# Linear attention's gate ahead of its chunks, the first pair's projections among them

**Trace summary.** One profiled execution on the slowest core, in us unless ns is written; L12 is line 12 of the kernel. 1 busy time (PEld: TensorE's weight loads), 2 busy tenths in 40 slices (PEclk: granted clock), 3 DMA queues, 4 the chain that ended last, 5 costly groups with the idle time before them and its releaser, 6 DMA issues.

```text
span 2106.6 us, 33344 instructions; the slowest of 8 cores (2074.2 to 2106.6 us)
## 1 busy us (share of the span) xinstructions
PE 1973.0 (94%) x12315; PEld 999.8 (47%) x12496; DVE 853.9 (41%) x1110; ACT 947.6 (45%) x1530; POOL 99.0 (5%) x109
## 2 busy tenths in 40 slices
PE   5998899999899999999989988999889999999998
PEld 2446455554344444444544563555434444444444
DVE  4556433327342035305574564332463410451065
ACT  7238355549430034215853473655683300440174
POOL 2000000000000000010020000000000000001000
PEclk9988899869999999999998788997899999999999
DMA  9820012541355555674457300125405555556623
GB/s 234 180 30 16 1 46 57 69 113 60 54 77 79 71 75 77 90 110 64 137 117 149 41 2 1 47 56 81 161 11 72 72 77 80 72 73 97 100 71 120
DMA packets 155932, 165.40 MB, mean 79 GB/s; under 512 B 55008, under 2 KB 141184, under 8 KB 155520
## 3 DMA queue, kind: packets, MB, share of 16 engines
q0 software_dynamic: 89584, 93.97, 32.1%
q1 hardware_dynamic: 66192, 69.30, 10.7%
HBM read 234.15 MB, written 23.07 MB: 122 GB/s over the span
## 4 chain that ended last, share of the span: by engine, by line
PE 79%; ACT 9%; issue 7%; DVE 3%; DMA 1%; ACTq 0%; DVEq 0%; POOL 0%; POOLq 0%
PE pp L321 36%; PE pp L686 21%; PE pp L529 5%; PE pp L559 5%; PE pp L548 4%; PE pp L583 3%; ACT junk L942 1%; DMA wbV<-w_in 1%; PE pp L629 1%; PE pp L590 1%; ACT ogg L854 1%; DVE orr L1196 1%; ACT orr L863 1%; DVE mixT L1200 1%; ACT ogg L852 1%
## 5 line engine op out<-in xcount | busy, mean ns | idle before, releaser
L1298 DVE SCALAR_TENSOR_TENSOR hidT<-pp,sqr 128x512 bf16<-128x512 f32 x256 | 175.4, 691 | 424.3 <-ACT sqr L978 423.9
L978 ACT ACTIVATE sqr<-pp 128x512 f32<-128x512 f32 x256 | 152.6, 597 | 262.0 <-PE pp L321 233.1
L321 PE MATMUL pp<-x2T,wbA 128*128 128x512 bf16 x1002 | 226.9, 384 | 17.5 <-DVE hidT L1298 15.2
L686 PE MATMUL pp<-wbB,hidT 128*128 128x512 bf16 x1004 | 223.2, 379 | 1.1
L686 PE MATMUL pp<-wbA,hidT 128*128 128x512 bf16 x1000 | 223.0, 379 | 1.3
L321 PE MATMUL pp<-x2T,wbB 128*128 128x512 bf16 x1006 | 222.7, 379 | 0.9
L995 ACT COPY fbuf<-pp 128x512 f32<-128x512 f32 x64 | 37.3, 582 | 388.3 <-PE pp L686 388.3
L904 ACT ACTIVATE ebf<-pp 128x1024 bf16<-128x1024 f32 (+1 forms) x120 | 121.1, 1009 | 146.9 <-PE pp L559 146.0
L321 PEld LDWEIGHTS pp<-x2T,wbA 128*128 128x128 bf16 x1024 | 101.0, 99 | 141.1 <-issue 23.9
L321 PEld LDWEIGHTS pp<-x2T,wbB 128*128 128x128 bf16 x1024 | 100.2, 98 | 120.8
L686 PEld LDWEIGHTS pp<-wbB,hidT 128*128 128x128 bf16 x1024 | 99.9, 98 | 120.0
(11 more groups left out here) (140 smaller groups left out, 2465.3 us busy)
## 6 DMA issues: line engine op xcount, KB each, us to landing
h<-x SPq DMA_DIRECT2D x32, 512.0 KB, 16.2
wbA<-w_mlp_in POOLq DMA_DIRECT2D x16, 1024.0 KB, 11.9
wbB<-w_mlp_in POOLq DMA_DIRECT2D x16, 1024.0 KB, 11.9
wbA<-w_mlp_out POOLq DMA_DIRECT2D x16, 1024.0 KB, 10.7
wbB<-w_mlp_out POOLq DMA_DIRECT2D x16, 1024.0 KB, 10.6
Vn<-v_natural SPq DMA_DIRECT2D x16, 768.0 KB, 7.1
h_between<-h SPq DMA_DIRECT2D x16, 512.0 KB, 2.6
h<-h_between SPq DMA_DIRECT2D x16, 512.0 KB, 13.2
```

Of the source, the lines that this page charges most:

```text
L321: ins = nc.tensor.matmul(ps, lhsT=lhs_list[i], rhs=rhs_list[i], start=(i == 0), stop=(i == n - 1))
L686: ins = nc.tensor.matmul(bank(OB[tt]), lhsT=hidT[:, blk * 8 + fc, tt * 128:(tt + 1) * 128], rhs=wb[:, fc, :], start=(blk == 0 and fc == 0) ...
L978: act_(out=sqr[:, q % 2, :], in_=bank(HB[q % 4]), func=AF.Square).then_inc(a_hsq, 1)
L1298: v.scalar_tensor_tensor(out=hidT[:, fb * 4 + q // 2, (q % 2) * 512:(q % 2 + 1) * 512], in0=bank(HB[q % 4]), scalar=0.0, in1=sqr[:, q % 2, ...
```

**Timings so far.**

| | before |
|---|---|
| median of 3 runs | 2109.55 us |
| profiled execution | 2107.92 us |
| span of its slowest core (core 4) | 2106.6 us |
| spans of the cores | 2074.2 to 2106.6 us |
| TensorE matmul busy | 1973.0 us, 94% |
| VectorE busy | 853.9 us, 41% |
| ScalarE busy | 947.6 us, 45% |
| mean granted TensorE clock, core 4 | 0.933 |
| stage of the chunks, layer 0 | 147.2 to 232.1 us |

**Task.**

```python
SEQ = 2048; D_MODEL = 1024; GLA_W = 512; GLA_HEADS = 4; GLA_DV = 128; GLA_DK = 64
for i in range(DEPTH):                      # DEPTH = 2
    xn = rmsnorm(h, pre_mix_g[i])
    proj = xn @ w_in[i]
    gq, gk, gv, gg, glr, dq, dk, dv = jnp.split(proj, IN_SPLITS, axis=-1)
    log_a = jax.nn.log_sigmoid((glr @ w_gla_a2[i] + b_gla_a[i]).astype(f32)) / GLA_TAU
    o_gla = gla_branch(gq, gk, gv, log_a)   # chunked: scores in a chunk, and a state from chunk to chunk
    o_gla = rmsnorm(o_gla, gla_norm_g[i]).reshape(B, S, GLA_W)
    o_gla = o_gla * jax.nn.silu(gg.astype(f32))          # the gate
    ...
    # for dil in (1, 4, 16): dilated_branch(qd, kd, vd, rel_bias, dil); joined by a softmax over their lse
    mix = jnp.concatenate([o_gla, o_dil], axis=-1).astype(h.dtype) @ w_out[i]
    h = h + rmsnorm(mix, post_mix_g[i])
    ...                                     # squared-ReLU MLP, then the gated layer input
```

**Modification.**

- The gate is made in 16 tiles of one head by 512 positions (stationary wbV, moving xnT) in place of 16 tiles of four heads by 128 positions. Tiles 0 to 12 lie in the steps in front, tiles 13 to 15 in the first three chunks. Its result, times the norm's gain, stays in a new tile sil over the place of h.
- The first pair's projections are split into 16 halves of four matmuls, which FIRST_AT puts into chunks 3 to 14. ScalarE copies its queries and VectorE its keys, into tiles of their own (q0T, k0T1, k0T4, k0T16).
- The matmul of the sums of squares is issued one chunk later, the last one behind the first logits. Outputs have three banks in place of two.
- Banks are given anew: decay has one bank for two, queries and keys together three for four, scores one for two; the turned keys of step 7 come in chunk 0.
- The load of Vn for pair 0 waits for chunk 12, and that for pair 1 for the last chunk and the first logits.

```diff
+FIRST_AT = [3, 4, 4, 5, 6, 6, 7, 8, 8, 9, 10, 10, 11, 12, 13, 14]
...
+    osq = nc.alloc_sbuf_tensor_at("osq", [128, 2, 512], F32, offset=nc.sbuf_base - 2 * D * 2)
...
+    sil = nc.alloc_sbuf_tensor_at("sil", [128, 4, 4, 512], F32, offset=h_base)
+    k0T16 = nc.alloc_sbuf_tensor_at("k0T16", [128, SEQ], BF16, offset=h_base + 32768)
...
+    LB = (4, 1, 3)
...
             def queries(u):
                 tg, pr = u // 2, u % 2
                 if u >= 2:
-                    nc.tensor.wait_ge(v_qg, 2 * (l * 8 + u - 1))
-                mm_acc(bank(2 + u % 2), [wbB[:, dc, pr * 128:(pr + 1) * 128] for dc in range(8)],
+                    nc.tensor.wait_ge(v_kd, l * 8 + u - 1)
+                mm_acc(bank(2 + (2 * u + 1) % 3), [wbB[:, dc, pr * 128:(pr + 1) * 128] for dc in range(8)],
...
+            def gate(i):
+                tg, hd = i // 4, i % 4
+                if i >= 2:
+                    nc.tensor.wait_ge(v_gate, l * 16 + i - 1)
+                elif i == 0:
+                    nc.tensor.wait_ge(d_wV, 16 * (2 * l + 2))
+                    nc.tensor.wait_ge(a_glr, l * 4 + 4)
+                mm_acc(bank(6 + i % 2), [wbV[:, dc, hd * 128:(hd + 1) * 128] for dc in range(8)],
+                       [xnT[:, dc, tg * 512:(tg + 1) * 512] for dc in range(8)]).then_inc(p_gg, 1)
             nc.tensor.wait_ge(d_wa2, 16 * (l + 1))
             decay(0)
-            decay(1)
             nc.tensor.wait_ge(d_wB, val_b(l, "qk"))
             for u in range(8):
                 queries(u)
                 if u == 0:
+                    decay(1)
                     nc.tensor.wait_ge(d_wA, val_a(l, "gv"))
                 values(2 * u)
+                if u >= 2:
+                    gate(2 * u - 3)
                 keys(u)
                 if u + 2 < 8:
                     decay(u + 2)
                 values(2 * u + 1)
+                if u >= 1:
+                    gate(2 * u - 2)
                 if u > 0:
                     keys_turned(u - 1)
-            keys_turned(7)
...
-            def gate(n):
-                k = l * 16 + n
-                if n >= 2:
-                    nc.tensor.wait_ge(v_gate, k - 1)
-                elif n == 0:
-                    nc.tensor.wait_ge(d_wV, 16 * (2 * l + 2))
-                    nc.tensor.wait_ge(v_gv, l * 16 + 16)
-                else:
-                    nc.tensor.wait_ge(v_kdn, l * 8 + 8)
-                for hd in range(4):
-                    ins = mm_acc(bank(6 + n % 2)[:, hd * 128:(hd + 1) * 128], [wbV[:, dc, hd * 128:(hd + 1) * 128] for dc in range(8)],
-                                 [xnT[:, dc, n * 128:(n + 1) * 128] for dc in range(8)])
-                ins.then_inc(p_gg, 1)
...
+                if n >= 3:
+                    nc.tensor.wait_ge(v_orn, k - 2)
+                elif n == 1:
+                    nc.tensor.wait_ge(v_kdn, l * 8 + 8)
...
-                    ob = bank(3 + n % 2)[:, hd * 128:(hd + 1) * 128]
+                    ob = bank(LB[n % 3])[:, hd * 128:(hd + 1) * 128]
...
+            def first_pair(i):
+                j = i // 2
+                if i == 0:
+                    nc.tensor.wait_ge(d_wA, val_a(l, "dq"))
+                    nc.tensor.wait_ge(v_gate, (l + 1) * 16)
+                elif i == 2:
+                    nc.tensor.wait_ge(d_wB, val_b(l, "dk"))
+                if i % 2 == 0 and j >= 2:
+                    if j % 2 == 0:
+                        nc.tensor.wait_ge(a_q0, l * 4 + j // 2)
+                    else:
+                        nc.tensor.wait_ge(v_k0, 3 * (l * 4 + j // 2))
+                for dc in range(4 * (i % 2), 4 * (i % 2) + 4):
+                    ins = nc.tensor.matmul(bank(6 + j % 2), lhsT=wbs[j % 2][:, dc, 0:128], rhs=xnT[:, dc, (j // 2) * 512:(j // 2 + 1) * 512],
+                                           start=(dc == 0), stop=(dc == 7), skip_group_check=True)
+                if i % 2 == 1:
+                    ins.then_inc(p_dqk, 1)
             scores(0)
-            gate(0)
             for n in range(16):
                 if n + 1 < 16:
                     scores(n + 1)
                 outputs(n)
-                if n + 1 < 16:
-                    gate(n + 1)
-                squares(n)
+                if n == 0:
+                    keys_turned(7)
+                if n < 3:
+                    gate(13 + n)
+                for i in range(16):
+                    if FIRST_AT[i] == n:
+                        first_pair(i)
+                if n > 0:
+                    squares(n - 1)
+        def last_squares(l):
+            nc.tensor.wait_ge(a_osq, l * 16 + 16)
+            nc.tensor.wait_ge(a_oln, l * 16 + 15)
+            nc.tensor.matmul(bank(2), lhsT=onesf[:, :], rhs=osq[:, 1, :], start=True, stop=True).then_inc(p_ssq, 1)
...
+                if pr == 0 and j == 0:
+                    nc.tensor.wait_ge(a_q0, (l + 1) * 4)
+                    nc.tensor.wait_ge(v_k0, (l + 1) * 12)
+                    nc.tensor.wait_ge(d_bias, 16 * (l + 1))
+                    nc.tensor.wait_ge(v_att, (l + 1) * 16)
+                    nc.tensor.wait_ge(v_orn, l * 16 + 14)
+                elif pr == 0 and j == 1:
+                    nc.tensor.wait_ge(a_oln, (l + 1) * 16)
+                    nc.tensor.wait_ge(v_orn, l * 16 + 15)
...
+                if pr == 0 and j == N16:
+                    nc.tensor.wait_ge(v_orn, (l + 1) * 16)
+                    nc.tensor.wait_ge(v_U, 30 * (l + 1))
...
-            for j in range(8):
-                project(0, j, range(8))
-            nc.tensor.wait_ge(v_gmix, (l + 1) * 16)
-            nc.tensor.wait_ge(d_bias, 16 * (l + 1))
             for pr in range(4):
                 for j in range(NDB):
                     logits(pr, j)
+                    if pr == 0 and j == 0:
+                        last_squares(l)
...
+            def gate(i):
+                k = l * 16 + i
+                tile = sil[:, i // 4, i % 4, :]
...
             softplus(0)
             for u in range(8):
                 if u + 1 < 8:
                     softplus(u + 1)
+                if u >= 2:
+                    gate(2 * u - 4)
                 decays(u)
+                if u >= 2:
+                    gate(2 * u - 3)
+            gate(12)
...
+            def first_queries(c):
+                nc.scalar.wait_ge(p_dqk, l * 32 + 2 * c + 1)
...
+                nc.scalar.mul(out=q0T[:, c * 512:(c + 1) * 512].rearrange("p (r b a) -> p r b a", b=4, r=4),
+                              in_=bank(6).rearrange("p (a b r) -> p r b a", b=4, r=4), mul=0.125).then_inc(a_q0, 1)
             for n in range(16):
                 if n + 1 < 16:
                     state(n + 1)
-                gate(n)
+                squares(n)
                 if n > 0:
                     root(n - 1)
-                squares(n)
+                if n < 3:
+                    gate(13 + n)
+                for c in range(4):
+                    if FIRST_AT[4 * c + 1] == n - 1:
+                        first_queries(c)
             root(15)
...
+            def gate(i):
+                k = l * 16 + i
+                nc.vector.wait_ge(a_gsg, k + 1)
+                v.scalar_tensor_tensor(out=sil[:, i // 4, i % 4, :], in0=bank(6 + i % 2), scalar=gng[:, l:l + 1], in1=sil[:, i // 4, i % 4, :],
+                                       op0=ALU.mult, op1=ALU.mult).then_inc(v_gate, 1)
             for u in range(8):
                 cumulated(u)
                 values(2 * u)
+                if u >= 2:
+                    gate(2 * u - 4)
                 queries(u)
                 values(2 * u + 1)
                 keys(u)
+                if u >= 2:
+                    gate(2 * u - 3)
                 if u > 0:
                     keys_turned(u - 1)
-            keys_turned(7)
+            gate(12)
...
+                v.tensor_tensor(out=orr[:, n % 2, :], in0=bank(LB[n % 3]), in1=orr[:, n % 2, :], op=ALU.mult).then_inc(v_orn, 1)
...
-                                in1=ogg[:, n % 2, :].rearrange("p (h q) -> p h q", q=128), op=ALU.mult).then_inc(v_gmix, 1)
+                                in1=sil[:, n // 4, :, (n % 4) * 128:(n % 4 + 1) * 128], op=ALU.mult).then_inc(v_gmix, 1)
...
+            def first_keys(c):
+                nc.vector.wait_ge(p_dqk, l * 32 + 2 * c + 2)
...
+                v.tensor_copy(out=k0T16[:, :].rearrange("p (s i) -> p s i", s=16)[:, :, 32 * c:32 * c + 32],
+                              in_=src.rearrange("p (a s) -> p s a", s=16)).then_inc(v_k0, 1)
+                v.tensor_copy(out=k0T1[:, tsl], in_=src).then_inc(v_k0, 1)
+                v.tensor_copy(out=k0T4[:, tsl].rearrange("p (r i) -> p r i", r=4),
+                              in_=src.rearrange("p (i r) -> p r i", r=4)).then_inc(v_k0, 1)
...
+                if n == 0:
+                    keys_turned(7)
                 if n > 0:
                     mix(n - 1)
+                if n < 3:
+                    gate(13 + n)
+                for c in range(4):
+                    if FIRST_AT[4 * c + 3] == n - 1:
```

(127 more changed lines are left out.)

59 lines of the change are left out of this document (26 added, 33 removed).

**Predicted.** TensorE bounds the front, a ring through the gate the chunks. Per layer 29 + 63 + 1 = 93 us against 104, 22 less in two layers, perhaps 3 more per layer: 2081 us, 1.4% faster, range 2058 to 2100.

**Outcome.** Run time went up by 0.65%.

| | before | changed |
|---|---|---|
| ratio of the executions, 95% interval | 1 | 1.0065 (1.0036 to 1.0095) |
| executions behind it | 2108.97 to 2111.23 us | 2123.45 and 2123.93 us |
| profiled execution, span of its slowest core | 2106.6 us (core 4) | 2122.4 us (core 6) |
| spans of the cores | 2074.2 to 2106.6 us | 2082.0 to 2122.4 us |
| TensorE matmul busy, slowest core | 1973.0 us | 1978.3 us |

The kernel became 0.65% slower. The median of all executions of the changed kernel, 2146.98 us, also holds two in which whole dies ran at a lower clock, and isn't used.

What follows compares the result with a forecast made beforehand.

Steps and rivals of the forecast that it cites:

- What bounds the kernel: Projections in front: TensorE all but full, 14.91 of 15 us; chunks: a 5.24 us ring through gate, root, orr and mixT.
- Thirteen gate tiles in front for 29 us: Projections before the linear attention: thirteen of sixteen gate tiles, about 2.2 us each, add 29 us to a full TensorE.
- The chunks from 104 to 64 us: Chunks with the first pair, per layer: 3.9 us a chunk, 63 us, plus 1 where the attention starts, against 104.
- a new ring over two chunks of 7 to 8 us: Chunks, squares one later: squares, root, orr, mixT, attm and outputs span two chunks, some 7 to 8 us.
- Spreading the pair among the chunks as a gain: Chunks 3 to 14: one or two projection halves of about 1.1 us each, counted inside 3.9 us a chunk.
- The tail and the idle time around, 3 us less per layer: Last chunk's tail, now behind the first logits, and idle time around the projections: perhaps 3 us less per layer.
- The strongest way to the other side, 2117 us: Fewer banks and late weight and Vn loads: stalls of 8 us in front and 10 later per layer, giving 2117 us.

**Why the prediction was wrong.**

The forecast was 2081 us, 1.4% faster, from 2058 to 2100; the kernel took 2123 us, 0.65% slower. Its sum for a layer was: 29 us more in front, 40 us less for the chunks with the first pair (104 to 64), and 3 us less in the idle time around.

**What bounds the kernel: right.** TensorE was full in front at either clock. In the chunks of the kernel before, a ring of 5.24 us through the gate's three ScalarE steps, the root and the two multiplies set the pace, not TensorE: at a mean granted clock of 0.82 (core 4) the stage took 104.8 us, at 0.98 (core 2) 103.8. With the gate out of the chunks and the pair behind them a chunk took 3.2 us.

**Thirteen gate tiles in front for 29 us: too high.** The front grew by 20.3 us on cores at full clock and by 26.5 us where the granted clock was 0.81. That is 1.6 and 2.0 us a tile. The price of 2.2 us was taken from a stretch at 0.81, and was a little high even for that.

**The chunks from 104 to 64 us: this step failed, and it is the main cause of the measured outcome.** The stage took 87.5 us; it gave back 17.5 us where 40 were counted on, and the 20.3 to 26.5 us added in front ate that up. The prediction had worked out a new ring over two chunks of 7 to 8 us. That was near: neighbouring chunks without a long wait took 4.36 and 3.59 us, and 6.4 us together where the pair was taken out of them. It counted the copies of the keys only as "delaying a few" chunks, inside a mean of 3.9 us, and missed where these copies stand. The keys have one bank. Their copies are queued on VectorE behind the multiplies of the chunk before, those wait for a root, and the root waits for squares that the change itself issues a chunk later, behind a projection. So TensorE, which needs the bank for the next half, waited 4.09 us in chunk 7 and 2.81 in chunk 10, and these chunks took 8.5 and 8.8 us instead of 3.9. With only the copies moved ahead of the multiplies on VectorE, nothing else changed, the stage fell from 87.5 to 72.7 us and the kernel to 0.9896 of the time before. With only the squares put back into their own chunk the stage fell to 73.3 us (ratio 0.9911). With both it fell to 64.6 us, and the kernel took 0.9851 of the time before (each ratio against the kernel before on the same chip). That these are the forecast's 64 us and 1.4% is partly luck. The 64 us were forecast for squares one chunk later, and with these, the copies moved, the stage took 72.7: putting the squares off, which the prediction counted on, cost 8 us there. And in the total a front priced too high (58 us for both layers, measured 35.5 us on the slowest core) makes up for an attention and a stretch between the layers that grew instead of shrinking. The Trainium skill, page "Perfetto Trace Analysis", section "Tensor Engine Instruction (MATMUL, LD_WEIGHTS)", says that VectorE and ScalarE take their instructions strictly in order; the trace agrees, with copies whose input was complete at 185.33 us starting at 194.20.

**Spreading the pair among the chunks as a gain: wrong as it was done.** It was to hide the 19 us that its projections and copies took behind the chunks of the kernel before. With the pair in one piece behind the chunks the stage was 76.6 us, 11 less than with it spread. Whether spreading pays once the two waits are gone isn't shown: the stage was then 64.6 us, but no run had the pair behind the chunks with the squares in their own chunk.

**The clock in the gaps: not thought of.** After the wait of 4.09 us four matmuls took 1.86 us and the squares behind them 1.58 on the chain, at a granted clock of 0.50 (196 to 198 us), the lower of the engine's two levels, 1.2 GHz; after 0.33 us, with the copies moved, they took 1.02. With spare matmuls in three such waits and the waits otherwise left in place the stage fell from 87.5 to 81.3 us. So some 6 us of the loss per layer are the clock, brought on by the waits. By the Trainium skill, page "TensorE: Matmul & The Clock Gate", section "HAM oscillation — how this bites in real kernels", gaps in TensorE's work let its clock fall back, and the work behind each gap starts slow; the trace agrees for this wait, by the numbers just given.

**The tail and the idle time around, 3 us less per layer: not found.** On the slowest core the attention behind took 3.7 and 7.2 us more than before, and the work between the first attention and the second front 5.3 us more; in the mean of the cores each attention took 3 us more. The traces show one part of it. After TensorE's wait of 5.41 us for the last copies of the keys, the attention starts at a granted clock of 0.50 (its first 10 us on core 6; 0.66 on core 4 before), and the second group of logits waits for the root's first step on the last squares, which the change issues behind the first logits. From the first group to the second passed 5.3 us in all sixteen attentions of the changed kernel, and 1.3 to 2.1 us before. So the tail put behind the first logits was not free, as the forecast had it. No run changed this alone, and the attention of layer 0 spread over the cores from 206 to 212 us in the changed kernel and from 201 to 208 before; what sets the rest stays open.

**The strongest way to the other side, 2117 us: near in size, partly in cause.** It named stalls of the full projections in front for want of banks, and late loads. The front had no stall (75.00 us busy of 75.00), and no wait for a load stood among the long ones in the chunks. Scarce banks were the right suspicion, but for the keys of the pair, in the chunks.

For the slowest core the sum reads: the two fronts took 147.0 us before and 182.5 after (+35.5), the two chunk stages 211.4 and 175.2 (-36.2), the rest 16.5 us more.

**What to carry to other kernels.**

Work that fills another engine's gaps must also have its clean-up placed: ask in which queue the copy that frees its bank stands, what the instructions ahead of it wait for, and whether that in turn comes after the work itself. A copy whose input is ready belongs ahead of one that must wait. Before a step is put off by a round, follow everything behind its result in every queue; here one line of order, on either engine, was worth 14 us in a stage of 87.5. And when a first fix falls short, look for the same wait elsewhere: the two together were worth 23 us, and left TensorE busy for 3.53 of the 3.58 us of a chunk.

**What the runs showed of the hardware that was not expected.**

- TensorE's granted clock in the front, a stage in which it is busy without a gap, differs by core and chip. In the kernel before 8 of 16 fronts ran at 0.81 and took 73.5 us, the others 62.2 at 1.00. In the changed kernel, on two chips, 2 of 16 did, and on a third chip none of the 64 fronts of four kernels. A longer full stage pays more for the same drop: 17.5 us in place of 11.3. Why a core gets the one or the other wasn't found.
- On core 6 an idle time of 4.09 us in chunk 7 of layer 0 sent the next four matmuls to 1.86 us in place of 1.02, and so did one of 2.33 us in chunk 3. Idle times of 0.33, of 1.99 (with the squares in their own chunk) and of 1.15 us, the last behind 2.96 us of spare matmuls, did not. The length alone doesn't decide: behind 2.81 us in chunk 10 of that core the eight matmuls took 3.57 us in layer 0 and 2.63 us in layer 1. What decides wasn't found.
